# Row sums by half tiles, an earlier second expert tile, and later gate inserts in a one-core PEER block

**Trace summary.** How to read it: one execution, slowest core, us unless ns; L and a number is a source line. 1 busy time by engine, 2 the same in 40 slices (tenths; PEclk the granted TensorE clock), 3 DMA queues, 4 the chain that set the end, 5 groups by cost and what they waited for, 6 DMA issues and landing times.

```text
span 3562.8 us, 50874 instructions
## 1 busy us (share of the span) xinstructions
PE 3507.9 (98%) x20053; PEld 3183.2 (89%) x20053; DVE 2171.1 (61%) x3773; ACT 1413.8 (40%) x1780; POOL 2045.6 (57%) x718
## 2 busy tenths in 40 slices
PE   7999999999999999999999999999999999999999
PEld 5777777777788888898999999999999999999999
DVE  6333434343685137897676767443577777777774
ACT  5544545555422223323444444433333333333332
POOL 2333333333344434377666667687777777777774
PEclk9999999999999999999999999999999999999999
DMA  4322222222344332288999898999999999999994
GB/s 153 134 105 101 94 88 96 83 99 85 119 142 180 119 114 95 92 312 347 346 364 350 345 366 348 355 380 385 379 375 370 361 373 365 387 371 366 370 368 167
DMA packets 184738, 895.04 MB, mean 251 GB/s; under 512 B 15720, under 2 KB 69224, under 8 KB 90600
## 3 DMA queue, kind: packets, MB, share of 16 engines
q1 hardware_dynamic: 59232, 399.47, 30.1%
q0 software_dynamic: 49392, 359.68, 25.5%
q10 hardware_dynamic: 75928, 133.30, 10.2%
HBM read 828.39 MB, written 69.21 MB: 252 GB/s over the span
## 4 chain that ended last, share of the span: by engine, by line
PE 59%; issue 22%; DVE 8%; POOL 6%; DMA 3%; ACT 1%; DVEq 0%; ACTq 0%; POOLq 0%; SPq 0%
PE ps L1524 56%; DVE ps L1309 6%; POOL w_lo L350 5%; PE ps L1754 2%; DMA expert_rows<-down_rows,idx 1%; DVE h_dense L1442 1%; DMA w_e_raw<-w_stream 1%; POOL w_e_lo L357 1%; DVE expert_rows L1296 0%; PE ps L1688 0%; DMA g_dram<-gate_buf 0%; DVE hn_lo L1139 0%; POOL expert_rows L385 0%; ACTq L847 0%; ACT w_e_hi L724 0%
## 5 line engine op out<-in xcount | busy, mean ns | idle before, releaser
L357 POOL TENSOR_TENSOR w_e_lo<-w_e_raw,w_e_hi 128x2048 fp32r<-128x2048 f32 x256 | 1184.5, 4628 | 476.4 <-ACT w_e_hi L724 474.9
L350 POOL TENSOR_TENSOR w_lo<-w_raw,w_hi 128x2048 fp32r<-128x2048 f32 x115 | 536.6, 4666 | 934.2 <-ACT w_hi L417 934.2
L1524 PE MATMUL ps<-sn_hi,w_e_hi 128*128 128x344 f32 x2048 | 664.2, 324 | 11.4 <-POOL w_e_lo L357 8.7
L1524 PE MATMUL ps<-act_hi,w_e_hi 128*128 128x344 f32 x2048 | 658.4, 321 | 11.4 <-DVE h_dense L1442 11.4
L1524 PE MATMUL ps<-sn_lo,w_e_hi 128*128 128x344 f32 x2048 | 655.3, 320 | 0.0
L1524 PE MATMUL ps<-act_hi,w_e_lo 128*128 128x344 f32 x2048 | 655.2, 320 | 0.0
L1524 PE MATMUL ps<-sn_hi,w_e_lo 128*128 128x344 f32 x2048 | 654.1, 319 | 0.0
L1524 PE MATMUL ps<-act_lo,w_e_hi 128*128 128x344 f32 x2048 | 651.5, 318 | 0.0
L724 ACT ACTIVATE w_e_hi<-w_e_raw 128x2048 fp32r<-128x2048 f32 x256 | 489.2, 1911 | 191.3 <-DMA w_e_raw<-w_stream 106.6
L1296 DVE SCALAR_TENSOR_TENSOR expert_rows<-expert_rows,ps 128x2048 f32<-128x2048 f32 x171 | 388.3, 2282 | 259.7 <-DMA expert_rows<-down_rows,idx 143.2
L1524 PE MATMUL ps<-xn_hi,w_hi 128*128 128x512 f32 x1088 | 447.2, 411 | 18.7 <-DVE xn_lo L927 18.7
(11 more groups left out here) (260 smaller groups left out, 4853.7 us busy)
## 6 DMA issues: line engine op xcount, KB each, us to landing
w_e_raw<-w_stream SPq DMA_DIRECT2D x256, 1024.0 KB
w_raw<-w_stream SPq DMA_DIRECT2D x116, 1024.0 KB, 4.8
gel_dram<-gel_all ACTq DMA_DIRECT2D x32, 704.0 KB
g_dram<-gate_buf ACTq DMA_DIRECT2D x11, 2048.0 KB
gel_in<-gel_dram ACTq DMA_DIRECT2D x32, 704.0 KB
g_exp<-g_dram ACTq DMA_DIRECT2D x32, 704.0 KB
gate_dram<-g_raw ACTq DMA_DIRECT2D x32, 256.0 KB, 2.0
g_in<-gate_dram ACTq DMA_DIRECT2D x16, 512.0 KB, 5.8
```

Of the source, the lines that this page charges most:

```text
L350: nc.gpsimd.tensor_tensor(wlo[s][:, :], raw[s][:, :], whi[s][:, :].bitcast(F32), ALU.subtract).then_inc(lo_ready, 1)
L357: nc.gpsimd.tensor_tensor(e_lo[j % 4][:, :], e_raw[j % 4][:, :], e_hi[j % 3][:, :].bitcast(F32), ALU.subtract).then_inc(lo_ready, 1)
L1524: m = mm(ps[:, bank, 0:width], lhs[:, w], r, start=(n % (3 * per) == 0), stop=(n % (3 * per) == 3 * per - 1))
```

**Old kernel.**

- time, median of 3 runs (lowest to highest): 3568.76 us (3567.64 to 3570.26)
- the profiled execution: its time, its span: 3564.6 us, 3562.8 us
- TensorE matmul busy: 3507.9 us (98%)
- VectorE busy: 2171.1 us (61%)
- ScalarE busy: 1413.8 us (40%)
- GpSimd busy: 2045.6 us (57%)
- granted TensorE clock, mean: 0.997 of full speed
- `low` of an expert tile (L357, GpSimd): 256 of 4628 ns
- dot with a gathered row (L1296, VectorE): 171 of 2282 ns
- row sum (L1309, VectorE): 169 of 2355 ns
- dense sum (L1442, VectorE): 512 of 512 ns

**Task.**

```python
def block(xt):                                   # hn = RMSNorm(h), 128 tokens at a time
    qry = (xt @ w_query).reshape(TOKEN_BLOCK, PEER_HEADS, 2, PEER_HALF)
    s1 = jnp.einsum('thd,hnd->thn', qry[:, :, 0], sub_keys1)
    s2 = jnp.einsum('thd,hnd->thn', qry[:, :, 1], sub_keys2)
    v1, i1 = lax.top_k(s1, PEER_TOPK)
    v2, i2 = lax.top_k(s2, PEER_TOPK)
    cand = (v1[..., :, None] + v2[..., None, :]).reshape(...)
    top_s, pos = lax.top_k(cand, PEER_TOPK)      # 16 of 256, for each of 8 heads
    idx = jnp.take_along_axis(cand_idx, pos, axis=-1)
    gate = jax.nn.softmax(top_s, axis=-1)
    u = expert_down[idx]                         # 16384 experts of width 2048
    vv = expert_up[idx]
    pre = jnp.einsum('td,thkd->thk', xt, u)
    act = jax.nn.gelu(pre, approximate=False) * gate
    return jnp.einsum('thk,thkd->td', act, vv)
```

**Change tried.** Items of the row work get a half tile instead of a tile. In the up stage a tile's rows stood together behind its second dense sum; now those of the first half stand there, and those of the second half behind the fourth. In the down stage the first half goes ahead of `low`, `product` and `sparse_acts`. The tile numbers of `ITEM_TILE`, which time the gathers, stay as they were. `FIRST_USED`, which times the gathers of the first 24 rows, gets later tiles. The second expert tile is rounded right behind the first on ScalarE; GpSimd waits for all scaled low chunks ahead of the second tile's `low`, and not ahead of the first gathers. The last query is copied out between scaled chunks. The gate matmuls and their copies move one tile later; the one-hots stay.

```diff
-FIRST_USED = [5, 9, 11, 14, 16, 18]
+FIRST_USED = [6, 10, 13, 16, 19, 21]
...
-ITEM_TILE = [T_GATES + (i - FIRST_ROWS) * DOT_TILES // (ADD_X - FIRST_ROWS) if i < ADD_X
-             else T_ACT + 1 + (i - ADD_X) * ADD_TILES // (N_ITEMS - ADD_X)
+ITEM_HALF = [2 * T_GATES + (i - FIRST_ROWS) * 2 * DOT_TILES // (ADD_X - FIRST_ROWS) if i < ADD_X
+             else 2 * T_ACT + 2 + (i - ADD_X) * 2 * ADD_TILES // (N_ITEMS - ADD_X)
              for i in range(FIRST_ROWS, N_ITEMS)]
+ITEM_TILE = [k // 2 for k in ITEM_HALF]
...
             for t in range(2 * EXPERT_TILES):
+                if t == 0:
+                    pool.wait_ge(slo_ready, CT)
                 if t + 1 < 2 * EXPERT_TILES:
                     low(t + 1)
                 if t == 1:
                     pool.wait_ge(idx3_ready, 1)
-                    pool.wait_ge(slo_ready, CT)
...
                         peer_hi(0)
+                        peer_hi(1)
...
             key_out(CT - 2)
-            peer_hi(1)
             for c in range(CT):
                 scaled_hi(c)
-            query_out(CT - 1, 1)
+                if c == CT // 2:
+                    query_out(CT - 1, 1)
             key_out(CT - 1)
...
                 for n in range(N_GATES):
-                    if GATE_TILE[n] == t:
+                    if GATE_TILE[n] + 1 == t:
                         gates_out(n)
...
-            def rows_of_tile(t):
+            def rows_of_half(k):
                 for i in range(FIRST_ROWS, N_ITEMS):
-                    if tile_of(i) == t and i != TURN_X:
+                    if ITEM_HALF[i - FIRST_ROWS] == k and i != TURN_X:
...
+                rows_of_half(2 * t)
                 k = t - T_FIRST - 3
...
                 if t == T_ACT:
                     sparse_acts()
-                rows_of_tile(t)
+                rows_of_half(2 * t + 1)
...
-                add_dense(g, 0)
-                if more:
-                    product(n, 0)
-                add_dense(g, 1)
-                rows_of_tile(t)
-                add_dense(g, 2)
-                if more:
-                    low(n, s, 0)
-                add_dense(g, 3)
...
+                for q in range(4):
+                    add_dense(g, 4 * q)
+                    if g + 1 < GROUPS:
+                        product(n + q, q)
+                    add_dense(g, 4 * q + 1)
+                    rows_of_half(2 * (t + q))
+                    add_dense(g, 4 * q + 2)
+                    if g + 1 < GROUPS:
+                        low(n + q, s, q)
+                    add_dense(g, 4 * q + 3)
+                    rows_of_half(2 * (t + q) + 1)
...
-                          for k, n in enumerate(n for n in range(N_GATES) if GATE_TILE[n] == t)}
+                          for k, n in enumerate(n for n in range(N_GATES) if GATE_TILE[n] + 1 == t)}
```

More of the change, by code:

```diff
@@ L1460, in _ @@
                 s, n, t = 1 - g % 2, 4 * g + 4, EXPERT_TILES + 4 * g
-                more = g + 1 < GROUPS
-                add_dense(g, 0)
-                if more:
-                    product(n, 0)
-                add_dense(g, 1)
-                rows_of_tile(t)
-                add_dense(g, 2)
-                if more:
-                    low(n, s, 0)
-                add_dense(g, 3)
[L1471 to L1497, removed]
+                for q in range(4):
[9 more added lines that the diff above has]
+                    rows_of_half(2 * (t + q) + 1)
                 if t <= T_SPARSE_OUT < t + 4:
```

**Estimate beforehand.** The prediction took TensorE, over 97% busy in the expert stage, as the bound, so only its waits count. Its sum was 3568.8 - 24 (row sums) - 3 (gates) + 15 (softmax stretch) = 3557 us, range 3540 to 3573.

**Effect.** New time over old: 1.0069, so slower.

| | before | after |
|---|---|---|
| time, median of 5 runs (lowest to highest) | 3567.64 us (3563.04 to 3570.26) | 3588.57 us (3585.67 to 3603.97) |
| ratio of the times, 95% interval | | 1.0069 (1.0046 to 1.0092) |
| the profiled execution: its time, its span | 3564.6, 3562.8 us | 3603.97, 3602.2 us |
| TensorE matmul busy | 3507.9 us | 3511.3 us |
| granted TensorE clock, mean | 0.997 | 0.990 |

The kernel became 0.7% slower; the prediction said 3557 us, with a range up to 3573. The execution that was profiled is the slowest of the five after, 15.4 us over their median; 7.2 us of that trace are one wait on a dense sum, near 3130 us, behind a load of the gates for which ScalarE sat 14.2 us; no other trace here shows one of that size.

The account below looks back on a forecast made before the run.

Parts of the forecast that it names:

- I estimate 15 us lost net in this stretch, between 5 and 23: Softmax chain beside the early down tiles: later gathers and waits outweigh the earlier start, 15 us lost net.
- the 6 us of the earlier start: Start of the experts: moved rounding and query bring the second tile some 6 us earlier, lost again at the softmax chain.
- some 7 us for the softmax: Turn of the scores in the eighteenth tile: TensorE waits perhaps 7 us.
- ten or more for the first gates: First gates, even one tile later: a wait of ten us or more.
- hardly come earlier: Exponential on ScalarE: held near its old time by later gathers, so the 6 us of the start are lost again.
- about 24 us less: Up stage: one row sum per half tile removes nearly all waits on dense sums, unless DMA queues take some back.
- the 3 us of the gates: Gate inserts placed behind their one-hots: up to 3 us of small waits saved.
- The sentence on the other side: Strongest way to a slower kernel: later gathers cost over 30 us, row sums win half, about 3585 us; slower: chance 0.15.

**Why the prediction was wrong.**

**The main cause.** The later list of gathers made the kernel slower. With the change as it is the kernel takes 3588.57 us; with the old list of the first 24 rows put back and all else of the change kept, 3548.96 us, against 3565.44 us for the kernel before in the same comparison. So the list costs 39.6 us inside a change that otherwise wins 16.5.

**How the list costs it.** GpSimd works its list in order: the gather of a row stands behind the remainder (4.6 us) of the tile two after the one that the list names, and remainders wait for ScalarE and TensorE. A later tile in the list puts one to three more remainders ahead of the gather. VectorE's top-16 work, the exponential on ScalarE, the softmax and the one-hots all stand behind dots with those rows, and TensorE in the end waits for each: 18.4 us for the remainder that ScalarE could round for only behind the exponential (5.9 before), 7.9 us for the softmax (none before), 17.4 us for the first one-hots (1.9 before). That is 35.9 us more; between the gelus of down tiles 13 and 26 the two traces part by 39.4 us. The other 3.5 us were not taken apart; the granted clock was 0.79, 0.87 and 0.79 in the three stretches of 40 us from 1600 to 1720 us (0.91, 1.00 and 1.00 before). The Trainium skill, "PSUM — Partial Sum Buffer", section "Engine vs sequencer instructions", calls the queues of ScalarE, VectorE and GpSimd strict first in, first out; the trace agrees, with three remainders (13.63 us) run one behind the other ahead of a gather for which VectorE sat 23.58 us.

**The step that failed: "I estimate 15 us lost net in this stretch, between 5 and 23".** The stretch is the softmax chain beside the down tiles from 13 on. The prediction added up the 6 us of the earlier start, which it saw lost again, some 7 us for the softmax and ten or more for the first gates. The mechanism was right, and all three waits were named; the term was mis-sized: net of the start, the profiled execution had lost 33.5 us by tile 26. The prediction held the exponential at its old place, since it would "hardly come earlier", so that only the 6 us of the start were lost there. In fact it came 6.6 us later than before (1629.02 against 1622.46 us), and TensorE's wait for the remainder behind it grew by 12.5 us. It came 12.6 us later than with the old list because earlier groups of rows, whose gathers the new list moves as well and at which the prediction did not look, were late already: the last dot of the third group began 11.8 us later than with the old list. The gates' term, "ten or more", was 15.5 us, and 3.5 us beyond the three waits were not counted.

**The second step that failed: "about 24 us less" from the row sums.** The 44 waits on dense sums did go, as said: 23.9 us on the weight loads before, one wait of another kind left after. But the half tiles alone won 10.5 us (3554.92 us against 3565.44). The kernel before made an exception for the last of every four up tiles: the low half of the group's last activations stood ahead of the rows there. The new loop gives that up and puts the low half behind a row sum and a dense sum, and TensorE waits for it at the start of 22 of the 32 groups, 9.8 us on the weight loads. With that low half ahead of the row sum and the old list, the kernel took 3539.75 us, 9.2 us less than without this move. The prediction counted what the new order takes away and not what it delays.

With 33.5 us for its 15, 10.5 for its 24 and nothing for the 3 us of the gates, the prediction's sum gives 3568.8 - 10.5 + 33.5 = 3591.8 us, against the measured 3588.57; the 33.5 is read from the slowest of five executions, so the two need not meet more closely.

**What held.** The earlier start won the 6 us that were forecast: the gelu behind the second tile came 6.0 us sooner. That the change with the old list is also 6.0 us faster than the half tiles alone is partly luck, since the gates' shift is in that number: in its trace the change with the old list stands 8.6 us ahead of the kernel before at tile 26 and 3.4 us at tile 127. The gates one tile later end TensorE's small waits for one-hots, but its waits for the gate buffer grew from 2.4 to 6.3 us with the old list, so no gain of them is shown; the 3 us set down for them were not there. The sentence on the other side, later gathers over 30 us and half of the row sums' gain, at 3585 us, is what happened, and was given too small a chance; it named no mechanism for either half, so that its figure comes so close owes something to luck.

**What to carry to other kernels.**

A prefetch that stands in an in-order queue is moved by everything ahead of it: read how long its data are waited for before making it later, or the chain of dots, softmax and gates behind it pays. (No list earlier than the old one was tried here.) When long operations are spread out to end one set of waits, look at what else the new order puts behind them, above all the last operand of the next group, and whether an old exception in the order was there for it. When an engine is made to start earlier, lists that time other work by its tiles move with it by themselves; shifting them by hand adds to that.

**What the runs showed of the hardware.**

- One low chunk of 128x344 on VectorE took 4531 ns instead of 564 while GpSimd computed a remainder, which the timeline of GpSimd before puts from 1492.48 us on:

```profile
1492.48 4.58 POOL L357 TENSOR_TENSOR w_e_lo<-w_e_raw,w_e_hi 128x2048 fp32r<-128x2048 f32 x1 [9.51 <-ACT w_e_hi L724]
```

  With the remainder behind the chunks the longest of the 16 took 578 ns. The Trainium skill, "SBUF — State Buffer", section "Who interferes with whom", says that a VectorE instruction with two SBUF inputs contends with a GpSimd instruction that reads SBUF, that the port pair which they share is an exclusive lock, and that the order of issue decides who blocks. The trace agrees: the chunk reads `h` and `sn_hi`, it began at 1492.90 us, behind the remainder, and lasted to 1497.43, and the remainder of 4.58 us to 1497.06.

- DMA queues that were busy 96% of the stretch from 2640 to 3040 us did not bound it: with the low half first the same 400 us moved 376 GB/s at a share of 0.98, against 368 GB/s at 0.96 before, and TensorE did not wait.

- The three long waits after were paid again in clock. In the wait of 18.4 us, from 1617.7 us on, the granted clock fell to 0.50 of full speed, where it stood when TensorE began again at 1636.08 us; from 1640 us it was 1.00:

```profile
1632.00:1636.00 4.00, 0.00 (x0) 0.00 (x0) 0.00 (x0) 3.53 (x5) 4.00 (x2) 0.50 0.00 0
1636.00:1640.00 4.00, 3.92 (x16) 3.92 (x17) 0.00 (x0) 1.74 (x1) 4.00 (x2) 0.60 0.44 180
1640.00:1644.00 4.00, 4.00 (x27) 4.00 (x26) 0.00 (x0) 0.00 (x0) 4.00 (x2) 1.00 0.00 0
```

  The columns are those of the windows above, of the kernel after: 16 matmuls in four microseconds, then 27. After the wait of 7.9 us it was 0.50 from 1657 to 1661 us, again with 16 matmuls, and after that of 17.4 us 0.50 from 1706.6 to 1710 us. Full speed is 2.4 GHz and the lower level 1.2 GHz.
